# One Silu activation at the top of every expert pass

### What is the reference?

```python
def moe_swiglu(h, w_router, w_gate, w_up, w_down):
    t = h.reshape(b * s, d)                               # 256 x 1024
    logits = (t @ w_router).astype(jnp.float32)
    top_vals, top_idx = lax.top_k(logits, TOP_K)          # 2 of 8
    gates = jax.nn.softmax(top_vals, axis=-1)
    combine = jnp.sum(jax.nn.one_hot(top_idx, N_EXPERTS, dtype=jnp.float32) * gates[..., None], axis=1)
    out = jnp.zeros_like(t)
    for e in range(N_EXPERTS):
        out = out + combine[:, e:e + 1] * swiglu(t, w_gate[e], w_up[e], w_down[e])
    return out.reshape(b, s, d)

def swiglu(h, w_gate, w_up, w_down):                      # 1024 -> 3584 -> 1024
    return (jax.nn.silu(h @ w_gate) * (h @ w_up)) @ w_down
```

### What was edited?

It adds one activation, a Silu of one column of `eps` into a column of `std` that is written again after the last expert, at the head of ScalarE's expert body. The body is traced twice: once in the loop over experts 0 to 6, once for expert 7.

```diff
             def expert(j, last):
+                act.activation(std[:, NORMS, 0:1], eps[:], ACT.Silu)
                 cls, whole = class_of(act, j), whole_of(act, j)
                 for u in range(JOB):
                     step(j, u, cls, whole, last)
```

### Where does the old version spend its time?

The page is one execution under the profiler, slowest core; times in us unless marked ns, Lnnn a source line. Parts: engine busy times, 40 slices in busy tenths (PEclk is TensorE's granted clock), DMA queues, the critical chain, the costliest instruction groups (busy, mean ns, idle before and its releaser), DMA issues.

```text
span 1819.0 us, 21669 instructions
## 1 busy us (share of the span) xinstructions
PE 1639.4 (90%) x7183; PEld 1295.9 (71%) x7184; DVE 1183.0 (65%) x971; ACT 1262.3 (69%) x1126; POOL 29.1 (2%) x35
## 2 busy tenths in 40 slices
PE   8989999997987799997799999999999779778777
PEld 6758888775766587776588788888887657556655
DVE  4644545469777688877685554555546678778667
ACT  5454443356468889878886774577646888987985
POOL 0000000005000000000000000000000000000000
PEclk9969999999888899998899999999999889889888
DMA  8502655460348799997896556656566879879884
GB/s 327 189 18 70 208 180 170 160 210 24 108 160 285 287 377 320 332 320 275 283 371 205 189 199 214 195 181 211 205 207 219 289 288 382 299 285 370 279 289 185
DMA packets 184409, 425.85 MB, mean 234 GB/s; under 512 B 8196, under 2 KB 11444, under 8 KB 184278
## 3 DMA queue, kind: packets, MB, share of 16 engines
q1 hardware_dynamic: 184278, 423.86, 66.6%
HBM read 422.77 MB, written 1.06 MB: 233 GB/s over the span
## 4 chain that ended last, share of the span: by engine, by line
PE 71%; ACT 11%; issue 11%; DVE 5%; ACTq 1%; DVEq 1%; DMA 0%; SPq 0%
PE ps L1617 14%; PE ps L1632 14%; PE ps L1261 6%; PE ps L1259 6%; PE ps L1260 6%; PE ps L1620 6%; PE ps L1629 4%; PE ps L1623 4%; ACT L483 3%; ACT whi L483 3%; PE ps L1694 2%; ACT L739 2%; DVE wlo L780 2%; PE ps L1301 1%; DVE cv L1013 1%
## 5 line engine op out<-in xcount | busy, mean ns | idle before, releaser
L780 DVE TENSOR_TENSOR wlo<-raw,whi 128x2048 fp32r<-128x2048 f32 x399 | 911.0, 2293 | 529.4 <-ACT whi L483 525.5
L483 ACT CAST whi<-raw 128x2048 fp32r<-128x2048 f32 x399 | 759.3, 1908 | 352.8 <-PE ps L1632 181.9
L1617 PE MATMUL ps<-whi,g_hi 128*128 128x512 f32 x896 | 304.6, 466 | 88.9 <-ACT e_a L739 85.2
L1617 PEld LDWEIGHTS ps<-whi,g_hi 128*128 128x128 f32 x896 | 182.0, 211 | 161.1 <-issue 102.0
L1632 PE MATMUL ps<-wlo,g_hi 128*128 128x512 f32 x896 | 268.1, 424 | 6.6 <-issue 5.8
L1632 PEld LDWEIGHTS ps<-wlo,g_hi 128*128 128x128 f32 x896 | 185.8, 208 | 56.6 <-issue 6.5
L1617 PE MATMUL ps<-whi,ea_hi 128*128 128x512 f32 x448 | 129.4, 412 | 21.0 <-ACT e_a L739 17.8
L483 ACT ACT_TABLE_LOAD x112 | 143.7, 1283 | 2.0
L1632 PE MATMUL ps<-wlo,ea_hi 128*128 128x512 f32 x448 | 127.5, 407 | 0.5
L1617 PEld LDWEIGHTS ps<-whi,ea_hi 128*128 128x128 f32 x448 | 82.8, 197 | 38.3 <-issue 16.0
L1632 PEld LDWEIGHTS ps<-wlo,ea_hi 128*128 128x128 f32 x448 | 87.0, 196 | 25.1 <-DVE wlo L780 4.2
(11 more groups left out here) (306 smaller groups left out, 2187.5 us busy)
## 6 DMA issues: line engine op xcount, KB each, us to landing
raw<-in_od_exp_gate_dram SPq DMA_DIRECT2D x112, 1024.0 KB, 5.5
raw<-in_od_exp_up_dram SPq DMA_DIRECT2D x112, 1024.0 KB, 5.5
raw<-in_od_exp_down_dram SPq DMA_DIRECT2D x112, 1024.0 KB, 5.0
raw<-in_ev_w_in_dram SPq DMA_DIRECT2D x12, 1024.0 KB, 11.2
raw<-in_ev_ffn_gate_dram SPq DMA_DIRECT2D x11, 1024.0 KB, 5.0
raw<-in_ev_ffn_up_dram SPq DMA_DIRECT2D x11, 1024.0 KB, 5.1
raw<-in_ev_ffn_down_dram SPq DMA_DIRECT2D x11, 1024.0 KB, 4.8
raw<-in_od_w_in_dram SPq DMA_DIRECT2D x10, 1024.0 KB, 5.1
```

The source lines that it names most:

```text
L483: act.copy(whi[:, r, :], raw[:, s, :]).then_inc(hi_done, 1)
L780: dve.tensor_tensor(wlo[:, r, :], raw[:, s, :], whi[:, r, :].bitcast(F32), ALU.subtract).then_inc(lo_done, 1)
L1617: pe.matmul(dst, a_hi, b_hi, start=first, stop=False)
```

### How fast was the old version?

| | before |
|---|---|
| median of 3 runs (lowest to highest) | 1819.68 us (1819.37 to 1820.93) |
| profiled execution, its span | 1820.81 us, 1819.0 us |
| TensorE matmul busy | 1639.4 us, 90% |
| ScalarE busy | 1262.3 us, 69% |
| VectorE busy | 1183.0 us, 65% |
| chain that ended last | PE 71%, ACT 11%, issue 11%, DVE 5% |
| TensorE's mean granted clock | 0.937 |
| read from HBM | 422.77 MB, 233 GB/s over the span with what is written |

### Faster or slower?

The kernel now needs 7.6% less time.

| | before | after |
|---|---|---|
| median (lowest to highest) | 1819.53 us (1819.34 to 1820.93), 4 runs | 1680.89 us (1679.45 to 1683.05), 4 runs |
| ratio to before, 95% interval | | 0.9238 (0.9222 to 0.9254) |
| profiled execution, its span | 1820.81, 1819.0 us | 1679.45, 1677.6 us |
| ScalarE busy | 1262.3 us, 69% | 1030.1 us, 61% |
| TensorE matmul busy | 1639.4 us, 90% | 1579.3 us, 94% |

The account below looks back on a forecast made before the run. It took the fold's round trip to set few-token chunks, weight transfers then to cap their passes, and TensorE to bound the other three: 1819.7 - 85 - 5 + 4, about 1734 us, range 1708 to 1768.

Parts of the forecast that it names:

- That the loads fall away: ScalarE's expert loop: with Silu's set known on entry, the 112 weight-copy and 35 folded-Silu loads go; one load a pass.
- its rival: At each branch's join the set is forgotten, all loads stay, eight activations are added: up to 1832 us; slower 0.05.
- That two of three loads a chunk count: Folded chunk: two loads lie between TensorE's end and restart, 2.57 us a chunk; the third delays the next copies.
- The price of a load: ScalarE, folded chunks: each of the three table loads costs 1.28 us.
- A chunk of 11.5 to 12 us: Each of 35 few-token chunks falls from 14.59 us, saving 2.6 to 3.1 us, 91 to 109 us in all.
- A pass of at least 119 us: Few-token passes: 44 MB of weights at about 370 GB/s needs at least 119 us; a pass takes 138 now.
- That caps the gain at 19 us a pass, 95 in all: Five few-token passes: the weights' transfer limit allows at most this gain; 85 us was counted.
- The limit of 370 GB/s: Weight transfers: full rate of about 370, taken from the down stage's 348 GB/s at a DMA share of 0.94.
- The other three passes, 5 us: Passes outside the five with few tokens: bound by TensorE, giving perhaps 5 us.
- The added activation, 4 us: ScalarE, one load a pass: under 8 x 1.6 = 13 us, mostly hidden, counted as 4 us.

Follow-up runs that it names:

- the long holds: Changed kernel, ScalarE held 1.12 us by seven small Copies after e_raw's copy and before the folded Silu: 1783.56 us; with a third behind the Silu 1785.68 us.
- the short holds: Changed kernel, ScalarE held 0.81 us by four Copies at two places of each folded chunk, after e_raw's copy and before the folded Silu: 1759.06 us.

### Why the forecast had the way right and the size wrong

The main cause of the measured 138.6 us lies in the five passes of experts with few tokens. In such a pass the gate of each of the seven chunks of columns is copied by ScalarE out of PSUM, its two halves are added on TensorE, it goes through Silu on ScalarE, and TensorE's next chunk waits for that Silu. Each of these 35 folded chunks lost two table loads of 1.28 us between the copy and the Silu, and with them most of TensorE's wait, behind which its granted clock had stood at 0.50 (1.2 GHz). A typical chunk went from 14.59 to 10.23 us (the mean from 15.00 to 11.01), and the five passes gained 128.1 us. Holding ScalarE twice for 1.12 us between copy and Silu in the changed kernel, with none of these loads in place, gave 103 of the 138.6 us back (1783.56 us).

- **That the loads fall away: right.** The forecast was that with Silu's set in place on entry every way through the branches leaves the same set, with one load a pass left; its rival, that the set is forgotten at each join of the branches, did not come. ScalarE's loads at the weight copies (112) and at the folded Silu (35) are gone; seven are left, at the new line. The Trainium skill, "ScalarE: Activation LUTs", "Table sets: the hidden batching unit", says that cheap functions such as copy are in every set; the trace agrees, 333 weight copies run among the Silus without a load.
- **That two of three loads a chunk count: right, though not for the reason given.** The forecast put both loads between TensorE's end and its restart. The first began at 1452.57 us, when TensorE still had about 4 us of other matmuls to do; it counted since ScalarE had no pause from the gate's copy to the Silu. The addition of the halves was done 3.4 us before the second load began, so it was not what the Silu waited for. A hold of 0.81 us behind the Silu, where the third load stood, cost 0.9 us in all, and a hold of 1.12 us there, beside two others, 2 us; two holds ahead of the Silu cost 78 us (0.81 us each) and 103 us (1.12 us each).
- **The price of a load: right within about a tenth.** The forecast took 1.28 us. Between copy and Silu the first load delayed what followed by 1.42. The Trainium skill, "ScalarE: Activation LUTs", "What ACT_TABLE_LOAD costs", gives 1283 ns for the load and about 2.66 us for the whole switch with a drain; here the load's row has the first number, and the second is not seen: the copy behind a load began 1.29 us after the load's start (1445.39 and 1446.68 us in the trace before).
- **A chunk of 11.5 to 12 us: this step failed, it was 10.23.** The forecast gave a chunk's gain as 2.6 to 3.1 us, of which 2.57 were the two loads; that left at most about half a microsecond for the clock, of which it said only that it should recover some. The clock's part is 1.55 us in the chunk shown and 1.72 in the mean, more than a load: from TensorE's restart to the end of the next gate 6.47 us with a wait of 3.6 us ahead, 4.92 with one of 0.7. Matmul groups of four that took 1.91 us after such a wait take 1.09; the granted clock there was 0.50 and is 1.00, that is 1.2 and 2.4 GHz, and over a pass it rose from 0.89 to 0.98. The kernel before with only its wait filled by spare matmuls gained 39 us net, 51 in these five passes: the clock's part alone.
- **A pass of at least 119 us, "That caps the gain at 19 us a pass, 95 in all": this step failed too, and it set the forecast.** It brought 91 to 109 us for the chunks down to 85. The limit of 370 GB/s was scaled up from a stretch with 348 GB/s at a DMA share of 0.94, as if share and rate rose together. Four of the five passes now take 111.6 to 114.2 us (the first, with the work ahead of the loop in it, 126.5); a whole one moves 393 GB/s, and ten microseconds show 408 at a share of 1.03. The trace before had already held 381 GB/s for 45 us. Without the cap the forecast's own terms would have given 1710 to 1728 us, still above 1680.89; most of what then remains is the clock's part. The Trainium skill, "HBM Reference", "Specifications (TRN2)", says that a core streaming alone gets well above its share of 358 GB/s, about 425; the trace agrees as far as its 408 go. By that figure a pass's 44 MB would take an estimated 104 us. What was true of the cap is small: with half of the bytes fetched about 3 us a pass came back, and then VectorE was busy for 104 of 109 us. VectorE is near its limit with all bytes as well, busy for 9.97 of the ten microseconds at 408 GB/s.
- **The other three passes, 5 us: 10.** The pass with one full tile gained 9.0 us, the two with most tokens 1.0 and 0.0. In the one with the full tile TensorE was busy for 135.18 of 140 us and is now for 130.96 of 131, so 4.8 us of waiting and 4.2 of busy time are gone; which loads had made them was not tried.
- **The added activation, 4 us: not isolated.** It and its load hold ScalarE for 1.4 us a pass (1.28 + 0.20, overlapping), at most 11 us in all.

### What carries over to other kernels?

In this kernel run-time branches with Silu on one way and Copy on the other had loads behind the join and at the next Silu, 182 in eight passes; one cheap call of the needed function ahead of the branches left seven. Price a stall of TensorE twice, the wait and the slow matmuls behind it, by comparing the same matmuls after a long and after a short wait. A transfer limit is at least the highest rate that some stretch of the trace shows, not a mean rate divided by its busy share. On an engine that works in order, count all that stands between the instruction waited for and the one that frees it, here two weight copies as well as the loads.

### What did the runs show of the hardware?

- What TensorE lost behind a wait varied from chunk to chunk (between the third and the seventh copy of a folded gate in a pass, 20 stretches a kernel, each from TensorE's restart to the next copy). Behind waits of 3.5 to 3.9 us, in the kernel before, it took 6.3 to 7.7 us, 6.94 in the mean. Behind waits of 2.9 us, with the long holds, 6.2 to 7.7, mean 6.43 (one wait was 3.6). Behind waits of 2.3 us, with the short holds, 6.5 us in 16 and 4.9 to 5.0 in four. In the changed kernel 18 of the 20 took 4.9 to 5.0, behind waits of 0.7 to 1.6 us; with spare matmuls ahead of waits of 1.0 to 1.4 us 19 of 20 did.
- The rate in a stretch of ten microseconds went up to 408 GB/s with the share of the DMA engines at 1.03, while 306 GB/s stood at 0.85: share and rate are not in proportion.
- With six `If`s a pass added on TensorE, two of the three passes that skip their bodies took 7.0 and 5.3 us longer, and each of these began with one gap of 4.4 us on TensorE that the profile puts down to issue; the third showed no such gap and took no longer. So the branches alone do not explain it, and what made the gaps stays open.
